# One set of PSUM banks for two projection stages, and two column blocks multiplied in the earlier stage

### What is the reference?

```python
xn = rms_norm(x, p['norm0_w'])
proj = xn @ p['w_in0']
pa, pb = proj[..., :A_COLS], proj[..., A_COLS:]
qkv, conv_new = causal_conv_silu(pa[..., :A_QKV], conv_buf, p['gdn_conv_w'])
q = l2_normalize(...); k = l2_normalize(...); v = ...
z_a = pa[..., A_QKV:A_QKV + A_VAL]
...
prev_row = (x_prev.astype(xn.dtype) @ p['w_in0'][:, A_COLS:])[:, None]
pb_prev = jnp.concatenate([prev_row, pb[:, :-1]], axis=1)
pb = (pb + (pb_prev - pb) * p['rwkv_mu']).astype(f32)
r, kb, vb, gb = (pb[..., i * B_W:(i + 1) * B_W] for i in range(4))
w_lo = pb[..., 4 * B_W:4 * B_W + B_LORA_W]
a_lo = pb[..., 4 * B_W + B_LORA_W:]
```

### What does the change do?

Both stages use one set of eight PSUM banks, allocated ahead of the first. At the end of the first stage, behind the transposes of its last turn, TensorE multiplies the LO block and block 1 into banks 0 to 5. Once the LO block is multiplied, ScalarE and GpSimd split the next block of the first kind, whose load is issued at the end of the stage's loads and stores; the second stage counts these as done (`sem_inc`) and starts by reading the banks out. In the second stage the product of its first block waits, third by third, for the read-out of the LO block.

```diff
--- before.py
+++ after.py
@@ -316,7 +316,7 @@
         g1 = sb("g1", [P, TILES + 1, AH])
         g2 = sb("g2", [P, TILES + 1, AH])
         g3 = sb("g3", [P, TILES + 1, AH])
-        bank = [ctx.enter_context(nc.psum_tensor(f"a_bank{i}", [P, 512], F32)) for i in range(8)]
+        bank = K.bank
         w_ld = [sem(f"w_ld{m}") for m in range(4)]
         proj = [sem(f"proj{m}") for m in range(4)]
         evac = [sem(f"evac{m}") for m in range(3)]
@@ -333,6 +333,7 @@
         low = [sem(f"low{m}") for m in range(4)]
         z_t, z_kept, z_last = sem("z_t"), sem("z_kept"), sem("z_last")
         g_high, g_low, g_rows = sem("g_high"), sem("g_low"), sem("g_rows")
+        next_p = sem("next_p")
         halo, tailed, tails_t, tails_kept, tails_out, par, pre_t, pre_k, gates, gate_a, gate_v, padded, dseq, pseq = [sem(n) for n in (
             "halo", "tailed", "tails_t", "tails_kept", "tails_out", "par", "pre_t", "pre_k", "gates", "gate_a",
             "gate_v", "padded", "dseq", "pseq")]
@@ -380,6 +381,8 @@
                     alone(sp, K)
                     sp.dma_start(col(s_conv.rearrange("b r c -> (b r) c")), tails[3:27, :, :]).then_inc(tails_out, 16)
                 over(sp, AH, body)
+                sp.wait_ge(low[0], AH + 1)
+                sp.dma_start(W[0][:, :, :], w_block(w_in, ACOLS, P)).then_inc(w_ld[0], 16)
                 for s, n in ((stored[0], 1), (stored[1], 1), (stored[2], 1), (stored[3], 2), (tails_out, 2)):
                     sp.wait_ge(s, 16 * n * AH)
                 sp.wait_ge(par, 16 * 8)
@@ -427,6 +430,7 @@
                         split(m, j + 1)
                     split(3, j + 1)
                 over(pool, AH, body)
+                split(0, AH + 1)
 
             @block.scalar
             def _(act):
@@ -517,6 +521,10 @@
                                        bias=-0.5 * math.log(P) if m == 0 else 0.0).then_inc(rs[m], 1)
                     split(3, j + 1)
                 over(act, AH, body)
+                act.wait_ge(w_ld[0], 16 * (AH + 1))
+                act.wait_ge(low[0], AH + 1)
+                act.wait_ge(next_p, 3)
+                act.activation(WP[0][0][:, :, :], W[0][:, :, :], ACT.Copy).then_inc(high[0], 1)
 
             @block.vector
             def _(dve):
@@ -662,6 +670,25 @@
                         mm = pe.transpose(bank[5][0:27, (m + 1) * P:(m + 2) * P], tail[:, m, :], K.ident[:, :])
                     mm.then_inc(tails_t, 1)
                 over(pe, AH, body)
+                for m in range(2):
+                    pe.wait_ge(high[m], AH + 1)
+                    pe.wait_ge(low[m], AH + 1)
+                    if m == 0:
+                        pe.wait_ge(evac[2], 3 * AH)
+                    else:
+                        pe.wait_ge(z_kept, 2 * AH)
+                        pe.wait_ge(z_last, AH)
+                        pe.wait_ge(tails_kept, AH)
+                    for g, (c, n) in enumerate(THIRDS):
+                        if g == 2:
+                            n = XC - c
+                        if m == 0 and g == 2:
+                            pe.wait_ge(logn[1], 3 * AH)
+                        for kt in range(KT):
+                            w = WP[m][0][:, kt, :], WP[m][1][:, kt, :]
+                            x = K.xh[:, kt, c:c + n], K.xl[:, kt, c:c + n]
+                            mm = products(pe, bank[3 * m + g][:, 0:n], w, x, kt == 0, kt == KT - 1)
+                        mm.then_inc(next_p, 1)
 
 
 def phase_rwkv_in(nc, K, w_in, w2, a2, S):
@@ -681,7 +708,7 @@
         par = sb("par", [P, 24])
         mus = sb("mus", [P, 17])
         lw, kk, G, E1, E2, E3, A = [sb(n, [P, TOK]) for n in ("lw", "kk", "g", "e1", "e2", "e3", "a")]
-        bank = [ctx.enter_context(nc.psum_tensor(f"b_bank{i}", [P, 512], F32)) for i in range(8)]
+        bank = K.bank
         w_ld = [sem(f"w_ld{m}") for m in range(4)]
         proj = [sem(f"proj{m}") for m in range(4)]
         evac = [sem(f"evac{m}") for m in range(4)]
@@ -708,7 +735,7 @@
         with nc.Block() as block:
             @block.sync
             def _(sp):
-                sp.dma_start(W[0][:, :, :], w_block(w_in, B0, P)).then_inc(w_ld[0], 16)
+                sp.sem_inc(w_ld[0], 16)
 
                 def body(j, more):
                     for m in range(4):
@@ -745,7 +772,7 @@
                     pool.wait_ge(high[m], k)
                     pool.tensor_tensor(WP[m][1][:, :, :], W[m][:, :, :], WP[m][0][:, :, :].bitcast(F32), ALU.subtract
                                        ).then_inc(low[m], 1)
-                split(0, 1)
+                pool.sem_inc(low[0], 1)
 
                 def body(j, more):
                     if more:
@@ -778,8 +805,8 @@
                         act.wait_ge(low[m], k - 1)
                     act.wait_ge(proj[m], 3 * k)
                     act.activation(WP[m][0][:, :, :], W[m][:, :, :], ACT.Copy).then_inc(high[m], 1)
+                act.sem_inc(high[0], 1)
                 keep(0, 0, 0)
-                split(0, 1)
                 keep(1, 0, 0)
                 act.wait_ge(mixed[0], 1)
                 act.activation(LO[0:64, :], LO[0:64, :], ACT.Tanh).then_inc(lo_a, 1)
@@ -944,6 +971,8 @@
                         pe.wait_ge(high[m], k)
                         pe.wait_ge(low[m], k)
                     for g, (c, n) in enumerate(THIRDS):
+                        if isinstance(k, int) and k == 1 and m == 0:
+                            pe.wait_ge(evac[0], g + 1)
                         if g == 1 and before_second:
                             before_second()
                         if g == 2:
@@ -972,9 +1001,8 @@
 
                 def nothing():
                     pass
-                project(0, 0, nothing)
-                project(1, 0, nothing)
-                pe.wait_ge(evac[0], 3)
+                pe.sem_inc(proj[0], 3)
+                pe.sem_inc(proj[1], 3)
 
                 def body(j, more):
                     later = not isinstance(j, int) or j > 0
@@ -3194,6 +3222,7 @@
                     K.wg, K.gp, K.rows = chip(early, "wg", [P, KT, 2 * AH]), chip(early, "gp", [P, 2, AH]), chip(early, "rows", [64, AQKV])
                     phase_norm(nc, K, A["x_prompt"], A["x_sample"], A["state_rwkv_shift"], A["norm0_w"], O["p_shift"], O["s_shift"],
                                A["w_in0"], A["gdn_conv_w"], A["state_gdn_conv"], A["gdn_a_log"], A["gdn_dt_bias"])
+                    K.bank = [rows.enter_context(nc.psum_tensor(f"k_bank{i}", [P, 512], F32)) for i in range(8)]
                     lora = (A["rwkv_mu"], A["rwkv_w0"], A["rwkv_w2"], A["rwkv_a0"], A["rwkv_a2"], A["rwkv_k_k"], A["rwkv_k_a"], A["rwkv_r_k"])
                     phase_gdn_in(nc, K, A["w_in0"], S, O["p_conv"], O["s_conv"], lora)
                 phase_rwkv_in(nc, K, A["w_in0"], A["rwkv_w2"], A["rwkv_a2"], S)
```

### What did one profiled run look like?

One profiled execution on the slowest core, in us unless ns is written; L12 is line 12 of the kernel. 1 busy time (PEld: TensorE's weight loads), 2 busy tenths in 40 slices (PEclk: granted clock), 3 DMA queues, 4 the chain that ended last, 5 costly groups with the idle time before them and its releaser, 6 DMA issues. The chain is left out here.

```text
span 1810.8 us, 31846 instructions
## 1 busy us (share of the span) xinstructions
PE 1635.0 (90%) x13400; PEld 1446.7 (80%) x13400; DVE 801.9 (44%) x1423; ACT 502.1 (28%) x1068; POOL 315.8 (17%) x267
## 2 busy tenths in 40 slices
PE   4999995999993979999999994999999999689997
PEld 3898895999982877777787672899999999578875
DVE  5345652477655456666676562300001010266553
ACT  5244533334331123322332232321111111031111
POOL 5221321112201102222112101321122121020000
PEclk7999997999996669999999996999999999779998
DMA  5131222233106424334426125221131210354332
GB/s 168 32 97 41 68 85 74 60 109 122 63 40 196 128 49 106 87 86 104 106 70 141 52 79 162 89 96 63 58 120 45 76 49 26 124 176 133 117 111 65
DMA packets 243936, 166.38 MB, mean 92 GB/s; under 512 B 86243, under 2 KB 225772, under 8 KB 243801
## 3 DMA queue, kind: packets, MB, share of 16 engines
q1 hardware_dynamic: 243800, 164.43, 31.4%
HBM read 106.51 MB, written 57.89 MB: 91 GB/s over the span
## 5 line engine op out<-in xcount | busy, mean ns | idle before, releaser
L2570 DVE SCALAR_TENSOR_TENSOR e_t<-e_t,e_bank 128x512 f32<-128x512 f32 (+1 forms) x20 | 12.6, 632 | 287.9 <-ACT e_t L2523 287.9
L1929 PE MATMUL c_bank<-c_wo,c_ot 128*128 128x512 f32 (+1 forms) x288 | 131.7, 610 | 5.1 <-ACT c_ot L1374 5.1
L85 PE MATMUL e_bank<-e_wp0h,e_xh 128*128 128x256 f32 x432 | 122.5, 283 | 1.5 <-issue 1.5
L86 PE MATMUL e_bank<-e_wp1l,e_xh 128*128 128x256 f32 x432 | 122.3, 283 | 0.0
L85 PE MATMUL e_bank<-e_wp1h,e_xh 128*128 128x256 f32 x432 | 122.3, 283 | 0.0
L87 PE MATMUL e_bank<-e_wp0h,e_xl 128*128 128x256 f32 x432 | 122.2, 283 | 0.0
L87 PE MATMUL e_bank<-e_wp1h,e_xl 128*128 128x256 f32 x432 | 122.2, 283 | 0.0
L86 PE MATMUL e_bank<-e_wp0l,e_xh 128*128 128x256 f32 x432 | 122.2, 283 | 0.0
L1929 PEld LDWEIGHTS c_bank<-c_wo,c_ot 128*128 128x128 f32 (+1 forms) x288 | 52.4, 188 | 70.3 <-issue 63.7
L85 PEld LDWEIGHTS e_bank<-e_wp0h,e_xh 128*128 128x128 f32 x432 | 82.9, 192 | 1.7 <-issue 1.7
L85 PEld LDWEIGHTS e_bank<-e_wp1h,e_xh 128*128 128x128 f32 x432 | 82.9, 192 | 0.0
(11 more groups left out here) (595 smaller groups left out, 4449.4 us busy)
## 6 DMA issues: line engine op xcount, KB each, us to landing
k_w<-in_w_in_dram SPq DMA_DIRECT2D x33, 512.0 KB, 5.4
e_w<-in_w_in_dram SPq DMA_DIRECT2D x16, 1024.0 KB, 6.6
scratch_rw<-b_x SPq DMA_DIRECT2D x16, 544.0 KB, 2.8
scratch_qkv<-a_o SPq DMA_DIRECT2D x12, 544.0 KB, 5.4
e_xs<-scratch_xnT SPq DMA_DIRECT2D x8, 544.0 KB, 4.0
scratch_ql<-e_qb SPq DMA_DIRECT2D x8, 544.0 KB, 3.2
n_x<-in_x_prompt_dram SPq DMA_DIRECT2D x8, 512.0 KB, 7.7
c_ra<-scratch_rw SPq DMA_DIRECT2D x16, 256.0 KB, 3.5
```

What stands on the lines that cost most here:

```text
L85: pe.matmul(out, w[0], x[0], start=first, stop=False)
L86: pe.matmul(out, w[0], x[1], start=False, stop=False)
L1929: mm = pe.matmul(bank[c][0:T, :], OT[:, kt, 0:T], wo[:, kt, 512 * c:512 * c + 512], start=(kt == 0), stop=(kt == KT - 1))
L2570: dve.scalar_tensor_tensor(out=t2, in0=t2, scalar=1.0, in1=two(b, at), op0=ALU.add, op1=ALU.mult).then_inc(ev(f"free{b}"), 1)
```

### How fast was the old version?

| | before |
|---|---|
| time, median of 3 runs | 1825.82 us (1822.04 to 1825.89) |
| the profiled execution's own time | 1812.48 us |
| its span | 1810.8 us |
| TensorE (PE) busy in the span | 1635.0 us (90%) |
| VectorE (DVE) busy | 801.9 us (44%) |
| ScalarE (ACT) busy | 502.1 us (28%) |
| GpSimd (POOL) busy | 315.8 us (17%) |
| mean granted clock of TensorE, share of full speed | 0.928 |

### What was predicted before the run?

TensorE was taken to bound both stages, idle only at their seam; two blocks moved into the gap, plus two waits of about 1.2 us, start the third block 17.8 us earlier, giving 1808 us (range 1803 to 1815 us).

### What happened to the run time?

New time over old: 0.990, so faster.

The kernel after took 1808.12 us (median of 4 runs, 1804.52 to 1809.34), the kernel before 1825.86 us in the runs beside it (4 runs, 1822.04 to 1829.06). The ratio is 0.990, with a 95% interval of 0.9876 to 0.9924: 17.7 us less, and by the interval 14 to 23 us less.

A forecast was written before the change was run, and what follows sets the result against it.

The forecast's parts named there:

- the seam between the stages is held by the other engines: Between projections and RWKV columns: last stores, fourth weight block's load and split keep TensorE idle for 17.62 us.
- the moved blocks end near 304 us: In the old gap: two column blocks of 12.1 us each end near 304.0 us, with TensorE arriving last.
- The weights of the third block: End of first stage: the added load, issued at about 291.9 us, is split by about 301 us, before TensorE arrives.
- the half-speed stretch behind the old gap: Start of the second stage: some 3 us of the gain is a stretch at clock 0.53, expected to vanish.
- The forecast's sum: At the seam: third block starts near 306.5 us instead of 324.31 us, 17.8 us earlier; later stages simply shift.
- two waits of 1.2 us each: After the moved blocks: 1.2 us of seam, then about 1.2 us until ScalarE has emptied the first bank.
- The feared other side: Clock falls at short waits for the turns; two blocks take 44 us, kernel about 5 us later, 1831 us; slower: 0.03.

### Why was the prediction right?

Forecast were 1808 us and a third column block of the second stage (the first whose product was not moved) that starts 17.8 us earlier; measured were 1808.12 us and 17.67 us. That the time fits to 0.1 us is luck: the interval of the measured gain is 14 to 23 us, and against two more profiles that keep the idle gap (44.23 and 44.31 us from the last transposes to the third block) the block starts only 16.7 to 16.8 us earlier. The main cause of the outcome: 24 us of TensorE work that needed nothing from the second stage was put behind the last transposes of the first stage, where TensorE had stood idle for 17.6 us while load and split of a late weight block kept that stage open. Between the stages the stretch from the last transposes to the third block fell from 45.16 to 27.49 us, and the rest of the RWKV stage, 232.24 us before and 232.31 us after, passed that on whole.

- That the seam between the stages is held by the other engines, not by TensorE, was right. With one block instead of two in the first stage the second stage began 18.4 us behind the last transposes, as before with none (18.1 us), and TensorE waited 5.79 us in front of it. So the first 12 us of moved work were free, and the stretch to the third block was shortened by 11.9 us. One detail was misread: the fourth block's load was not issued behind the last stores but ahead of them (287.29 us, the last store at 290.83 us); the split still ended last, at 296.08 us, 0.7 us behind the landing of that store.
- That the moved blocks end near 304 us, with TensorE the last to arrive, was right: 305.12 us, in an execution whose first stage ran 1.24 us later. The weights of the third block, expected at about 301 us, were split at 302.92 us. The margin is 2.2 us, not 3.
- That these weights must be fetched early was only implied by the forecast, and it is a large part of the gain: with the two blocks moved but this load and split left in the second stage, the third block waited 7.33 us for them, the clock fell to 0.50, and the stage behind the projections began, counted from the last transposes, 9.6 us earlier than before instead of 17.6. The kernel took 1817.89 us, 9.5 us below before (2 to 14 by the interval).
- That about 3 us of the gain are the half-speed stretch behind the old gap was right in kind at the seam, too high in size. Matmuls without use in the gap of the kernel before, nothing moved, kept the clock at 1.00 and shortened the stretch to 42.80 us, which is 1.4 to 2.4 us below the three executions with an idle gap (44.23 to 45.16 us). The whole time did not get shorter with it: 1830.86 us beside 1827.57 us, 0 to 7 us more by the interval, and where that goes is open. The forecast's sum did not depend on the 3 us, since it took the old start of the third block from the trace and built the new one from full-speed blocks.
- That two waits of 1.2 us each remain was close: from the end of the blocks to the third block 2.76 us passed (305.12 to 307.88), with waits of 1.17 and 1.35 us.
- The feared other side, a clock that falls at the short waits around the transposes and halves the speed of the moved blocks, did not come: the granted clock was 1.00 from 280.39 to 320.00 us. The clock did fall in idle times of 5.79 and 7.33 us, and held through 1.36, 2.47 and 2.80 us with little or no work. The Trainium skill, page "TensorE: Matmul & The Clock Gate", part "The HAM clock gate", states that throttled is the default state and that activity releases it. The traces agree, with 0.50 behind the stops of 5.79 and 7.33 us, and 1.00 where matmuls without use stood in the gap. The price of that other side was also summed wrongly: with moved blocks that end at 324 us and the forecast's own two waits, the third block starts at about 326.4 us, some 2 us later than the 324.31 us of before, and not 5.
- PSUM banks shared by the two stages, with no work moved, changed nothing (1825.45 us beside 1827.39 us, idle time 17.73 us).

What the forecast did not see is how little the profiled executions say about the total here. They differ by 3.2 us, not 17.7, because the mixing stage behind the projections was 14 us shorter in the profile of before; the same unchanged kernel, profiled again, took 600 us there instead of 583. What sets the length of that stage from one execution to the next was not tested. The timed runs are coarse too: with one block moved in place of two the kernel took 1809.42 us, about as little as with the whole change, though its third block started 5.8 us later behind the last transposes. What each part of the change is worth is shown by the stretches at the seam, not by the whole times.

### What carries over to other kernels?

Find out who closes a stage before filling its end: where the last load and its split hold it open, any ready work of the waiting engine is free up to that point. Work beyond that point closes the stage itself, and what it wins is lost again unless what comes next (here the next weights) is fetched ahead as well. Share the buffers, here the PSUM banks, across the two stages so that results can outlive the boundary. And when a stage elsewhere varies by more than the change is worth, compare the stretches cut at the same instructions, not the spans.

### What did the runs show of the hardware?

The mixing stage, of unchanged code and with the same instruction counts, took 582.3, 583.1, 590.8, 597.2, 599.8, 600.0, 601.1 and 603.2 us in the eight profiles, and its mean granted clock went the other way: 0.89, 0.88, 0.87, 0.86, 0.86, 0.86, 0.86, 0.85. Windows of 24 us, about a quarter of the way in, show a stretch in which the clocks of before and after lie far apart; the columns are stretch, length, busy us (count) of PE, PEld, DVE, ACT and POOL, granted clock, DMA share, GB/s; before first, then after:

```profile
700.55:724.55 24.00, 23.18 (x462) 19.05 (x460) 14.79 (x32) 6.88 (x16) 1.65 (x4) 1.00 0.48 139
724.55:748.55 24.00, 23.70 (x158) 18.60 (x157) 18.96 (x42) 6.95 (x32) 6.56 (x6) 1.00 0.27 52
```

```profile
684.19:708.19 24.00, 23.28 (x399) 17.97 (x397) 8.84 (x17) 5.87 (x12) 3.08 (x4) 0.73 0.41 114
708.19:732.19 24.00, 24.00 (x183) 22.51 (x182) 14.93 (x36) 2.56 (x8) 4.82 (x4) 0.84 0.31 76
```

At the same distance from the stage's start (144 to 192 us) one execution had 1.00 and the other 0.73 and 0.84. This goes with the length; that it is the cause was not tested. Whole times of one kernel spread by 26 us (1812.98 to 1839.25 us in 28 runs of the kernel before), more than this change is worth. In the profiles the mixing stage makes up most of such a difference: 17 of the 19 us between the two profiles of the kernel before.

Behind the idle gap of 17.6 us TensorE's matmuls of 364 columns followed each other every 0.30 us, and from 3.4 us (one execution) or 5.9 us (another) into the second stage on every 0.17 us. With matmuls without use in the gap the clock was 1.00 throughout, and the stretch to the third block was 1.4 to 2.4 us shorter; the whole time was not.
